# Rotary halves exchanged by SBUF transfers in place of TensorE products, in a hybrid conv and attention layer

## What was changed

The rotation matrix and its 32 products are gone. After ScalarE's bf16 copy of a query or key group into one of four ring buffers, SyncE issues four transfers of 32 partitions each, which write the copy with neighbouring blocks of 32 partitions exchanged into a second ring of four; the sign is now in the sine table. VectorE multiplies that second ring by the sines, two groups behind the cosine products. The cosine products have four buffers in place of two. Each of the 16 query groups now follows one of the 16 conv gate groups, and the 16 key groups come behind them. The new buffers lie in space that is free at that time.

```diff
@@ prog_pe
-        def rot(n):
-            b = n % 2
-            pe.wait_ge(s_qb, n + 1)
-            if n >= 2:
-                pe.wait_ge(s_t2, n - 1)
-            pe.matmul(PB[:, b, :], lhsT=rotm[:], rhs=qbb[:, b, :], start=True, stop=True).then_inc(s_rot, 1)
...
         pe.wait_ge(d_w[0], SLAB_VALUE[3])
+        pe.wait_ge(d_w[1], SLAB_VALUE[4])
         for i in range(16):
-            fm_group(48 + i, 0, i % 4, i // 4)
-        pe.wait_ge(d_const, 16 * 8)
-        for n in range(32):
-            slot = 1 + n // 16
-            if n % 16 == 0:
-                pe.wait_ge(d_w[slot], SLAB_VALUE[4 + n // 16])
-            fm_group(64 + n, slot, n % 4, n % 16 // 4)
-            if n > 0:
-                rot(n - 1)
-        rot(31)
+            fm_group(48 + 2 * i, 0, i % 4, i // 4)
+            fm_group(49 + 2 * i, 1, i % 4, i // 4)
+        pe.wait_ge(d_const, 16 * 7)
+        pe.wait_ge(d_w[2], SLAB_VALUE[5])
+        for n in range(16):
+            fm_group(80 + n, 2, n % 4, n // 4)
 
         def conv(g):
-            if g < 2:
-                pe.wait_ge(s_t2, 32)
-            else:
+            if g >= 2:
                 pe.wait_ge(s_cv, g - 1)
@@ prog_act
+        def rope_copy(n):
+            act.wait_ge(s_pj, 50 + 2 * n if n < 16 else 65 + n)
+            if n >= 4:
+                act.wait_ge(d_q[n % 4], 64 * (n // 4))
+            act.activation(out=qb4[:, n % 4, :], in_=PA[:, (49 + 2 * n if n < 16 else 64 + n) % 4, :],
+                           func=AF.Copy).then_inc(s_qb, 1)
@@ prog_dve
         def rope_sin(n):
-            dve.wait_ge(s_rot, n + 1)
-            dve.tensor_tensor(out=rt2[:, n % 2, :], in0=PB[:, n % 2, :],
-                              in1=sinT[:, n % 16 // 4 * 512:(n % 16 // 4 + 1) * 512], op=ALU.mult).then_inc(s_t2, 1)
...
+            dve.wait_ge(d_q[n % 4], 64 * (n // 4 + 1))
             if n >= 2:
                 dve.wait_ge(s_add, n - 1)
-            dve.tensor_tensor(out=rt1[:, n % 2, :], in0=PA[:, n % 4, :], in1=cosT[:, tc * 512:(tc + 1) * 512],
-                              op=ALU.mult).then_inc(s_t1, 1)
+            dve.tensor_tensor(out=rs2[:, n % 2, :], in0=qs4[:, n % 4, :],
+                              in1=sinT[:, n % 16 // 4 * 512:(n % 16 // 4 + 1) * 512], op=ALU.mult).then_inc(s_t2, 1)
+
+        def rope_cos(n):
+            dve.wait_ge(s_qb, n + 1)
+            if n >= 4:
+                dve.wait_ge(s_add, n - 3)
+            dve.tensor_tensor(out=rc4[:, n % 4, :], in0=PA[:, (49 + 2 * n if n < 16 else 64 + n) % 4, :],
+                              in1=cosT[:, n % 16 // 4 * 512:(n % 16 // 4 + 1) * 512], op=ALU.mult).then_inc(s_t1, 1)
+
+        dve.wait_ge(d_cs, 32)
+        dve.wait_ge(s_u, 16)
+        for n in range(32):
+            rope_cos(n)
+            if n >= 2:
+                rope_sin(n - 2)
+        rope_sin(30)
         rope_sin(31)
@@ prog_sp
+        for n in range(32):
+            sp.wait_ge(s_qb, n + 1)
+            if n >= 4:
+                sp.wait_ge(s_t2, n - 3)
+            for blk in range(4):
+                sp.dma_start(out=qs4[32 * (blk ^ 1):32 * (blk ^ 1) + 32, n % 4, :],
+                             in_=qb4[32 * blk:32 * blk + 32, n % 4, :]).then_inc(d_q[n % 4], 16)
```

More of the change, by code:

```diff
@@ L49, in build @@
     c_identb = din("c_identb", [128, 128], BF16)
-    c_rot = din("c_rot", [128, 128], BF16)
     c_phase = din("c_phase", [128, 128], BF16)
@@ L66, in build @@
     identb, _ = sb("identb", [128, 128], BF16)
-    rotm, _ = sb("rotm", [128, 128], BF16)
     phm, _ = sb("phm", [128, 128], BF16)
@@ L86, in build @@
     thb, _ = sb("thb", [128, 2, 512], F32)
-    qbb, _ = sb("qbb", [128, 2, 512], BF16)
-    rt1, _ = sb("rt1", [128, 2, 512], F32)
-    rt2, _ = sb("rt2", [128, 2, 512], F32)
+    sb("rope", [128, 5120], BF16)
     cb, cb_at = sb("cb", [128, 2, 512], BF16)
@@ L98, in build @@
     sinT, _ = sb("sinT", [128, S], F32, at=Z_at + 8192)
+    qb4, _ = sb("qb4", [128, 4, 512], BF16, at=Z_at + 16384)
+    qs4, _ = sb("qs4", [128, 4, 512], BF16, at=Z_at + 20480)
+    rc4, _ = sb("rc4", [128, 4, 512], F32, at=Z_at + 24576)
+    rs2, _ = sb("rs2", [128, 2, 512], F32, at=Z_at + 32768)
     cT, _ = sb("cT", [128, NGR, TAU], F32, at=Z_at)
@@ L123, in build @@
     d_x = [sem("d_x%d" % i) for i in range(NT)]
+    d_q = [sem("d_q%d" % i) for i in range(4)]
     d_w = [sem("d_w%d" % i) for i in range(3)]
     d_o = [sem("d_out%d" % i) for i in range(3)]
-    s_xtp, s_pj, s_rot, s_cm, s_sm, s_pw, s_sc, s_pv, s_ybt, s_po = [
-        sem("pe_" + n) for n in ("xtp", "proj", "rot", "conv", "stat", "pw", "score", "pv", "ybt", "po")]
+    s_xtp, s_pj, s_cm, s_sm, s_pw, s_sc, s_pv, s_ybt, s_po = [
+        sem("pe_" + n) for n in ("xtp", "proj", "conv", "stat", "pw", "score", "pv", "ybt", "po")]
     s_rms, s_lam, s_th, s_sga, s_qb, s_v, s_csq, s_g, s_la, s_sil, s_e, s_ybe, s_f = [
@@ L180, in wait_acc_free @@
                 pe.wait_ge(s_u if g % 2 else s_th, g // 2 - 7)
-            elif g < 64:
-                pe.wait_ge(s_sga, g - 47)
+            elif g < 80 and g % 2 == 0:
+                pe.wait_ge(s_sga, (g - 48) // 2 + 1)
             elif g < 96:
-                pe.wait_ge(s_qb, g - 63)
-                pe.wait_ge(s_t1, g - 63)
+                n = (g - 49) // 2 if g < 80 else g - 64
+                pe.wait_ge(s_qb, n + 1)
+                pe.wait_ge(s_t1, n + 1)
             else:
@@ L386, in prog_act @@
             act.activation(out=thb[:, p % 2, :], in_=PA[:, 2 * p % 4, :], func=AF.Tanh, scale=0.5).then_inc(s_th, 1)
+        def rope_copy(n):
[4 more added lines that the diff above has]
+                           func=AF.Copy).then_inc(s_qb, 1)
         for i in range(16):
-            act.wait_ge(s_pj, 49 + i)
-            act.activation(out=sga[:, i % 4, i // 4 * 512:(i // 4 + 1) * 512], in_=PA[:, i % 4, :],
+            act.wait_ge(s_pj, 49 + 2 * i)
+            act.activation(out=sga[:, i % 4, i // 4 * 512:(i // 4 + 1) * 512], in_=PA[:, 2 * i % 4, :],
                            func=AF.Silu).then_inc(s_sga, 1)
[L391 to L395, removed]
+            rope_copy(i)
+        for n in range(16, 32):
+            rope_copy(n)
         for g in range(NGR):
@@ L475, in prog_dve @@
                           op0=ALU.mult).then_inc(s_cst, 1)
-        dve.wait_ge(d_const, 16 * 8)
+        dve.wait_ge(d_const, 16 * 7)
         dve.tensor_tensor(out=lam4[:, 0, :], in0=lam4[:, 0, :], in1=lam4[:, 1, :], op=ALU.mult)
@@ L640, in prog_pool @@
         for n in range(32):
-            if n == 0:
-                pool.wait_ge(s_pj, 64)
+            if n == 16:
+                pool.wait_ge(s_pj, 79)
                 load_slab(6)
-            if n == 16:
                 pool.wait_ge(d_u, 16 * 32)
@@ L651, in prog_pool @@
                     out=QT[:, ct, :].rearrange("p (a i r) -> p r a i", a=4, r=16)[:, 4 * tc:4 * tc + 4, :, :],
-                    in0=rt1[:, n % 2, :].rearrange("p (r a i) -> p r a i", r=4, a=4),
-                    in1=rt2[:, n % 2, :].rearrange("p (r a i) -> p r a i", r=4, a=4),
+                    in0=rc4[:, n % 4, :].rearrange("p (r a i) -> p r a i", r=4, a=4),
+                    in1=rs2[:, n % 2, :].rearrange("p (r a i) -> p r a i", r=4, a=4),
                     op=ALU.add).then_inc(s_add, 1)
             else:
-                pool.tensor_tensor(out=KT[:, ct, tc * 512:(tc + 1) * 512], in0=rt1[:, n % 2, :],
-                                   in1=rt2[:, n % 2, :], op=ALU.add).then_inc(s_add, 1)
+                pool.tensor_tensor(out=KT[:, ct, tc * 512:(tc + 1) * 512], in0=rc4[:, n % 4, :],
+                                   in1=rs2[:, n % 2, :], op=ALU.add).then_inc(s_add, 1)
         pool.wait_ge(s_pj, 96)
@@ L710, in prog_sp @@
             load_x(t)
-        for dst, src in ((rotm[:], c_rot), (phm[:], c_phase), (half[:], c_half),
+        for dst, src in ((phm[:], c_phase), (half[:], c_half),
                          (wtab[:], taps.rearrange("p (g b) -> p g b", g=NGR)),
@@ L764, in _consts @@
     idb = np.eye(128, dtype=np.float32).astype(ml_dtypes.bfloat16)
[L765 to L771, removed]
     phase = np.kron(np.eye(NPH), np.full((32, 32), 1.0 / C)).astype(np.float32)
@@ L778, in _consts @@
     cosT = np.cos(ang)[idx].astype(np.float32)
-    sinT = np.sin(ang)[idx].astype(np.float32)
-    return {"c_identb": idb, "c_rot": rot.astype(ml_dtypes.bfloat16), "c_phase": phase.astype(ml_dtypes.bfloat16),
+    sign = np.where(np.arange(128) % 64 < 32, -1.0, 1.0)
+    sinT = (np.sin(ang)[idx] * sign[:, None]).astype(np.float32)
+    return {"c_identb": idb, "c_phase": phase.astype(ml_dtypes.bfloat16),
             "c_half": half, "c_cos": np.ascontiguousarray(cosT), "c_sin": np.ascontiguousarray(sinT)}
```

## What the kernel has to compute

```python
def rope(t, seq_len):
    ...
    cos = jnp.cos(ang)[None, :, None, :].astype(t.dtype)
    sin = jnp.sin(ang)[None, :, None, :].astype(t.dtype)
    t1, t2 = t[..., :half], t[..., half:]
    rot = jnp.concatenate([-t2, t1], axis=-1)
    return t * cos + rot * sin

def reference(x, norm_g, w_in, ...):
    h = rmsnorm(x, norm_g[l])
    p = jnp.einsum("bsd,de->bse", h, w_in[l])
    a_val, a_glu, a_gate, q, k, v, b_gate = ...        # 512 columns each, of p
    y_a = conformer_conv_branch(a_val, a_glu, ...) * jax.nn.silu(a_gate)
    y_b = diff_attention_branch(q, k, v, ...) * jax.nn.silu(b_gate)   # rope on q and k
    y = jnp.concatenate([y_a, y_b], axis=-1)
    x = x + jnp.einsum("bse,ed->bsd", y, w_out[l])
    return rmsnorm(x, final_norm_g)
```

## The kernel as it stood

| what | value |
|---|---|
| time, median of 3 runs | 612.62 us (611.45 to 612.66) |
| the profiled execution: its own time | 611.87 us |
| the profiled execution: span of its slowest core (core 2) | 610.0 us |
| spans of the 8 cores | 603.7 to 610.0 us |
| TensorE busy | 565.0 us, 93% |
| ScalarE busy | 372.1 us, 61% |
| VectorE busy | 244.7 us, 40% |
| GpSimd busy | 178.9 us, 29% |
| ScalarE copies of the query and key groups (line 395) | x32, 19.1 us |
| VectorE cosine products (line 512) | x32, 22.0 us, 688 ns each |
| GpSimd query sums (line 650) | x16, 35.5 us, 2572 ns each |

### One profiled run, no edit

How to read it: one execution, slowest core, us unless ns; L and a number is a source line. 1 busy time by engine, 2 the same in 40 slices (tenths; PEclk the granted TensorE clock), 3 DMA queues, 4 the chain that set the end, 5 groups by cost and what they waited for, 6 DMA issues and landing times.

```text
span 610.0 us, 13390 instructions; the slowest of 8 cores (603.7 to 610.0 us)
## 1 busy us (share of the span) xinstructions
PE 565.0 (93%) x4850; PEld 305.8 (50%) x4880; DVE 244.7 (40%) x402; ACT 372.1 (61%) x497; POOL 178.9 (29%) x186
## 2 busy tenths in 40 slices
PE   0799999999999799989899999999999999989994
PEld 0354444444434244334466666666666666654331
DVE  1575212003667887494522222222222222226566
ACT  2564111333222122574499999999999999965333
POOL 2222000005997665330003333333222222220000
PEclk9999999999999799999799999999999999999998
DMA  8967944403000180002640000000000000007884
GB/s 161 294 205 134 222 69 94 81 23 70 1 1 2 21 118 1 1 2 78 155 81 2 2 3 2 3 3 1 3 2 3 2 2 3 2 8 238 255 283 182
DMA packets 14670, 42.84 MB, mean 70 GB/s; under 512 B 2832, under 2 KB 6928, under 8 KB 13328
## 3 DMA queue, kind: packets, MB, share of 16 engines
q1 hardware_dynamic: 11056, 30.40, 16.2%
q0 software_dynamic: 3264, 11.54, 11.9%
q10 hardware_dynamic: 288, 0.07, 0.0%
HBM read 43.04 MB, written 8.39 MB: 84 GB/s over the span
## 4 chain that ended last, share of the span: by engine, by line
PE 45%; ACT 35%; issue 7%; DMA 6%; DVE 5%; ACTq 1%; POOL 0%; SPq 0%; DVEq 0%; POOLq 0%
ACT Eb L419 33%; PE PA L192 22%; PE PA L199 7%; PE PB L245 6%; PE PA L344 4%; DMA out<-rbuf 4%; DMA xf<-x 3%; DVE rbuf L601 1%; PE PA L280 1%; PE PB L280 1%; PE PB L208 1%; DVE cT L545 1%; PE PB L169 1%; PE PB L309 1%; ACTq L418 1%
## 5 line engine op out<-in xcount | busy, mean ns | idle before, releaser
L419 ACT ACTIVATE Eb<-PA 128x1024 bf16<-128x1024 f32 x256 | 235.7, 1121 | 2.3 <-PE PA L293 2.1
L309 PE MATMUL PB<-Vg,Eb 128*128 128x129 bf16 x2048 | 162.1, 223 | 0.3 <-ACT Eb L419 0.3
L309 PEld LDWEIGHTS PB<-Vg,Eb 128*128 128x128 bf16 x2048 | 117.6, 98 | 55.0 <-issue 54.9
L192 PE MATMUL PA<-hT,wsl 128*128 128x512 bf16 x628 | 142.4, 379 | 0.7
L293 PE MATMUL PA<-QT,KT 64*128 64x256 bf16 x1024 | 101.7, 273 | 3.0 <-DVE hT L553 2.6
L192 PEld LDWEIGHTS PA<-hT,wsl 128*128 128x128 bf16 x640 | 62.2, 98 | 75.1 <-issue 0.6
L566 DVE RECIPROCAL small<-PB 128x4 f32<-128x4 f32 x32 | 5.8, 183 | 159.3 <-PE PB L309 151.2
L199 PE MATMUL PA<-wsl,hT 128*128 128x512 bf16 x249 | 59.5, 387 | 8.0 <-ACT Gt L409 3.1
L679 POOL TENSOR_TENSOR at_t<-at_o 128x512 f32<-128x512 f32 x16 | 16.6, 1040 | 153.1 <-DVE at_o L574 153.1
L344 PE MATMUL PA<-wout,hT 128*128 128x512 bf16 x250 | 56.1, 379 | 3.5 <-DVE rbuf L595 3.1
L293 PEld LDWEIGHTS PA<-QT,KT 64*128 64x128 bf16 x1024 | 36.5, 94 | 31.8 <-issue 5.1
(11 more groups left out here) (77 smaller groups left out, 513.1 us busy)
## 6 DMA issues: line engine op xcount, KB each, us to landing
xf<-x SPq DMA_DIRECT2D x32, 512.0 KB, 8.3
out<-rbuf SPq DMA_DIRECT2D x16, 512.0 KB, 5.1
wsl<-w_in POOLq DMA_DIRECT2D x7, 1024.0 KB, 10.5
u<-uT SPq DMA_DIRECT2D x32, 64.0 KB, 4.7
wpw<-w_pw POOLq DMA_DIRECT2D x4, 512.0 KB, 12.7
wout<-w_out POOLq DMA_DIRECT2D x1, 2048.0 KB, 16.3
cosT<-c_cos SPq DMA_DIRECT2D x1, 1024.0 KB, 16.1
sinT<-c_sin SPq DMA_DIRECT2D x1, 1024.0 KB, 24.2
```

Source lines behind the costliest of these rows:

```text
L192: ins = pe.matmul(PA[:, g % 4, :], lhsT=wsl[:, slot, dt, col * 128:(col + 1) * 128], rhs=hT[:, dt, tc * 512:(tc + 1) * 512], start=(dt == ...
L309: ins = pe.matmul(PB[:, 2 * st + q2, j * 256:j * 256 + 129], lhsT=Eb[:, g % 3, j, kp * 256 + q2 * 128:kp * 256 + (q2 + 1) * 128], rhs=Vg[: ...
L419: act.activation(out=Eb[:, g % 3, :, :], in_=PA[:, 2 * (g % 2):2 * (g % 2) + 2, :], func=AF.Exp, scale=0.125).then_inc(s_e, 1)
```

## On the chip

Slower: a run takes 1.9% more time than it did.

| | before | with the change |
|---|---|---|
| time, median of 4 runs | 612.08 us (611.45 to 612.66) | 622.96 us (622.02 to 626.41) |
| ratio to before, 95% interval | | 1.0188 (1.0145 to 1.0231) |
| the profiled execution: its own time / span of its slowest core | 611.87 / 610.0 us | 626.41 / 624.9 us |
| start of the first conv product, median of the 8 cores (least to most) | 206.9 us (205.9 to 208.5) | 217.95 us (215.0 to 219.2) |

The change makes the kernel slower by 1.9%, about 11 us. Every time and ratio here is of executions in the faster of the two states that the chip shows. The profiled execution of the change is the slowest of its four, so the two profiled executions lie further apart than the medians: the span of a core, in the median of the eight, rose by 12.2 us, from 607.55 to 619.75 us.

The account below looks back on a forecast made before the run. The prediction took TensorE to set the pace of the rotary stage: 7.6 us gained there and 3.2 us lost before the conv give -4.4 us, so 608.2 us, with a range of 605.0 to 617.5 us.

Parts of the forecast that it names:

- priced an issue at 0.34 us: End of the rotary stage: each SyncE transfer issue costs 0.34 us, as a plain transfer; three issues counted as 1.0 us.
- the case on the other side: Key groups: issues cost 0.597 us, SyncE ends 10 us behind TensorE, conv about 5 us later, 617.5 us; slower had chance 0.29.
- the prediction's sum: Rotary stage to conv start: 7.6 us gained on TensorE, 3.2 us lost at the end, net -4.4 us.
- TensorE's part: Rotary stage: without rotation products and waits for VectorE and GpSimd, TensorE reaches the end of the keys 7.6 us earlier.
- The end of the stage: Last key group to first conv product: 5.9 to 8.6 us in place of 3.8 us, expected loss 3.2 us.

## Afterwards

### Why the prediction was wrong: an issue of 0.59 us, four for each group

**The cause.** The change makes SyncE issue four transfers of 32 partitions for each query or key group. An issue takes 0.59 us in the changed kernel's trace, so a group takes about 2.55 us of the queue, against 1.74 us that TensorE needs for a key group. Over the 16 key groups the queue falls behind; on the slowest core its last issue starts at 213.75 us, and the conv, which waits for a tap matrix built behind the last sine product, starts 11.05 us later than before (217.95 against 206.9 us in the median of the cores). The time rose from 612.08 to 622.96 us. Shown by two runs: with the two other suspects (a weight load that shares the DMA engines, and GpSimd's key sums) taken out of the key groups and the four issues kept, the kernel took 622.19 us; with those taken out and one issue of 128 partitions for each group, 606.85 us. The first leaves out the rotary sum of the keys, the second also the exchange of halves, so neither is a better kernel. The 15 us between them are the issues' price when nothing else stands behind them.

**The step that failed.** The prediction priced an issue at 0.34 us, read from a store of SBUF to HBM, because the new transfers are plain rows. A row that it also had, 0.597 us for the transfers that already went from SBUF to SBUF in 32-partition pieces, was the nearer one, and was used only for the case on the other side. With 0.34 us four issues are 1.36 us and fit into TensorE's 1.74 us; with 0.59 us they don't. In the prediction's sum the sign hung on this price. On the chip two terms that the sum left out, below, also stood in the way: with one issue of 0.465 us for a group, less than the forecast price of four, the kernel was still slower than before, 619.31 us.

**The case on the other side was the right mechanism, sized too small.** The prediction also gave the way in which it would fail: issues at the dearer price, SyncE 10 us behind TensorE, and 617.5 us. It took 2.39 us for a group, four issues and nothing between them. The queue's true period was about 2.55 us: one issue of 0.51 and three of 0.59 us, gaps of 0.04 us between them and one of 0.15 us behind the last. That is 16 groups x 0.16 = 2.6 us more. In the key groups of the profiled execution three issues also took 1.59, 1.31 and 1.22 us in place of 0.59, 2.35 us more; the last two fell where the weight load filled the DMA engines. Why they took longer is open: with that load moved away, one issue still took 1.42 us. Together that gives 622.45 us, near the 622.96 us measured; the sum is rough, since a transfer landed in 1.8 us where the case had 2.0 to 4.7.

**TensorE's part was right.** The prediction said that without the rotation products TensorE would end the last key group 7.6 us earlier than at 203.78 us. In the run with one issue for each group and the other two suspects away it ended at 196.10 us, 7.7 us earlier (each on its run's slowest core). The end of the stage was a little cheaper than reckoned there: 5.1 us from the last group to the first conv product (196.10 to 201.23), where 5.9 to 8.6 us with four issues were forecast. That kernel took 0.9898 (0.9857 to 0.9939) of the time of the one before, about 6 us less, somewhat more than the forecast gain of 4.4 us. TensorE's gain was there; what the change puts behind it, the issues first, ate it and more.

**What the prediction put at nothing.** Two more limits stand close behind the issues. With one transfer of 128 partitions for each group, without the exchange of halves and with everything else as in the change, the kernel still took 619.31 us, and its first conv product came at 211.3 us. There VectorE needed 2.03 us for a key group, because its sine product, which now has both inputs in SBUF, took 1.5 us in place of 0.68 when GpSimd was adding. The Trainium skill has this in "SBUF — State Buffer", section "Who interferes with whom": an instruction of VectorE with two inputs in SBUF contends with one of GpSimd that reads SBUF, and one with at most one such input, outside its 2-port modes, does not. The traces agree on both halves: 1.49 us beside a key sum with the change, 0.69 us before, when one input was a PSUM bank. The other limit is the 1 MB weight load, whose collision with the transfers held VectorE for 4.42 us in that run and 6.46 us with the change. With four issues both are mostly hidden: taking both away moved the time from 622.96 to 622.19 us only, and the first conv product from 217.95 to 216.65 us. How they share the 10.65 us between the two single-issue runs (211.3 against 200.65 us) was not measured one by one.

**The order was not the cost.** With the transfers kept and the query groups put back behind the gate groups, one execution took 640.54 us, with the conv starting 13.1 us later than with the change. Spreading the query groups gives the queue twice the time for each, and more than halves the delay of the conv: 24.15 us behind the kernel before without it, 11.05 us with it. The order with the rotation products kept was not tried.

**A second queue is no cure.** With two of the four issues on ScalarE's queue the kernel took 620.05 us, and 616.9 us with the weight load late as well; I had expected 611 to 618 and 610 to 613 us. ScalarE's two issues (0.51 and 0.87 us) and its copy (0.61 us) then made a period of 2.30 us, again longer than TensorE's 1.74 us.

### What to carry to other kernels

Count the issues as work of the engine that gives them: number of transfers for a step times the duration of an issue of the nearest existing transfer (same source, target and partitions), set against the step's time on the engine that paces it. Where they don't fit, fewer and wider transfers are the first thing to try: one of 128 partitions took 0.465 us where four of 32 took about 2.55 us. That one left the exchange of halves out; whether the exchange can be had in fewer than four transfers was not tried. The Trainium skill gives like advice for another reason, in "DMA: Bandwidth & Descriptors", section "Rules for kernel authors": rather one transfer of 128 partitions than two on disjoint halves of them, because the two share the same DMA engines. The time of issue measured here is a second reason. When an operand moves from PSUM to SBUF, look whether the other input is in SBUF and GpSimd works at the same time.

### What was not expected of the hardware

- An issue of 32 partitions from SBUF to SBUF took 0.59 us and one of 128 partitions 0.465 us; a store of 128 partitions to HBM took 0.34 us. Why the three differ was not settled; bytes are not it.
- On two queues at once, the second issue on ScalarE's took 0.87 us. Giving issues to two queues brought the period of a group from 2.55 only to 2.30 us.
- Transfers of 32 KB that usually land 1.8 us after issue took up to 7.8 us beside a 1 MB load; with the load moved away, no transfer issued in that stretch took more than 2.9 us.
- What delays the first conv product arrives at the end in nearly full size: by -6.3, +4.3, +7.0, +9.75 and +11.05 us at that product, against about -6.2, +3.8, +7.0, +9.2 and +10.9 us in the time (the time against the kernel before on the same chip). In the run with one transfer of 128 partitions +4.4 us became +6.2 us. There the cores split, four at 209.1 to 209.5 us and four at 213.1 to 214.3 us, and the time is that of the slowest core.
